# Five weight buffers at the start, a longer warm-up, and VectorE's order changed in a hybrid decoder layer

## The diff under test

- Pieces 3 and 4 get two more buffers, in the place where the values stand later. Pieces 5 to 7 then reuse the buffers of pieces 0 to 2, and the two extra ones are not used again. GpSimd's writing of ones in that place moves behind its window work.
- The two halves of piece 0 are issued by ScalarE, ahead of its table load. The loads `w_if` and `page_row` move from behind piece 0 to behind piece 2 and its window block.
- 22 warm-up multiplications in the place of 12; TensorE waits for each block of `xn` by itself in the first piece.
- VectorE: `split_gate_weights` comes behind `take("mq", 1)`; `take_gates(7)` and the copy to `v_tok` come behind `attend(0)`; the first copy of `ple` comes ahead of the sum of squares.
- End: VectorE squares the last block, the ScalarE table load comes behind the squares, and the result is scaled and stored in four parts, by SyncE and ScalarE by turns.

```diff
-WARM_UP = 12
+WARM_UP = 22
...
+EARLY = 2
+def before(p):
+    if p < RING + EARLY or FIRST_WIDE <= p < FIRST_WIDE + WIDE - RING:
+        return None
     if p < FIRST_WIDE:
+        return p - RING - EARLY if p < 2 * RING + EARLY else p - RING
+    return p - WIDE
...
         def weights(p):
-            return w[:, SLOT[p]] if SLOT[p] < RING else w_wide[:, SLOT[p] - RING]
+            if SLOT[p] < WIDE:
+                return w[:, SLOT[p]] if SLOT[p] < RING else w_wide[:, SLOT[p] - RING]
+            at = (SLOT[p] - WIDE) * TILES * P
+            return place_v[:, at:at + TILES * P].rearrange("p (t n) -> p t n", t=TILES)
...
-                for p in range(NP):
+                for p in range(1, NP):
                     load(p)
                     if p in WINDOW_AFTER:
                         load_window(WINDOW_AFTER.index(p))
-                    if p == 0:
+                    if p == 2:
                         sp.dma_start(w_if[:, :, :], io["w_if"]).then_inc(sem("w_if_in"), 16)
...
-                for half in range(2):
-                    rows = slice(half * KD // 2, (half + 1) * KD // 2)
-                    sp.wait_ge(sem("y_ready"), half + 1)
-                    sp.dma_start(io["y_own"][:, rows, :], y[:, rows, :]).then_inc(sem("stored"), 16)
+                for part in (0, 2):
+                    sp.wait_ge(sem("y_ready"), part + 1)
+                    sp.dma_start(io["y_own"][:, 2 * part:2 * part + 2, :], y[:, 2 * part:2 * part + 2, :]).then_inc(sem("stored"), 16)
...
                             for t, (tile, k) in enumerate(tiles):
+                                if p == 0 and b == 0:
+                                    pe.wait_ge(sem("xn_ready"), k + 1)
...
+                for done, tiles in ((sem("w_first"), slice(0, KD)), (w_landed[0], slice(KD, TILES))):
+                    sc.dma_start(w[:, 0, tiles], ...).then_inc(done, 16)
                 sc.preload_act_table_set(EXP_LN)
...
-                split_gate_weights()
                 dve.wait_ge(sem("x_rstd"), 1)
                 nc.vector.tensor_tensor(rstd_sq[:, :], rstd[:, :], rstd[:, :], ALU.mult)
                 take("mq", 0)
                 sum_window(0)
                 take("mq", 1)
+                split_gate_weights()
...
-                take_gates(7)
-                dve.wait_ge(sem("sv_turned"), 1)
-                nc.vector.tensor_copy(v_tok[:, NPRE, :], m0[:, :]).then_inc(sem("v_tok_ready"), 1)
...
                 attend(0)
+                take_gates(7)
+                dve.wait_ge(sem("sv_turned"), 1)
+                nc.vector.tensor_copy(v_tok[:, NPRE, :], m0[:, :]).then_inc(sem("v_tok_ready"), 1)
...
-                dve.wait_ge(sem("mlp_squared"), KD // 2)
-                sum_blocks(squares[:, :, 0:NT], sq_sum[:, 0:NT], sem("mlp_sq_summed"))
                 for g in range(KD // 2):
+                    if g == 1:
+                        dve.wait_ge(sem("mlp_squared"), KD // 2)
+                        sum_blocks(squares[:, :, 0:NT], sq_sum[:, 0:NT], sem("mlp_sq_summed"))
...
-                    if k == KD - 1:
-                        sc.preload_act_table_set(EXP_LN)
                     if k >= 1:
                         sc.wait_ge(sem("end_added"), k)
                         nc.scalar.activation(squares[:, k - 1, 0:NT], h[:, k - 1, OWN], ACT.Square).then_inc(sem("end_squared"), 1)
+                sc.preload_act_table_set(EXP_LN)
                 sc.wait_ge(sem("end_summed"), 1)
                 rms(rstd[:, 0:NT], m2[:, 0:NT], NT, -0.5, sem("end_rstd"))
+                for part in (1, 3):
+                    sc.wait_ge(sem("y_ready"), part + 1)
+                    sc.dma_start(io["y_own"][:, 2 * part:2 * part + 2, :], y[:, 2 * part:2 * part + 2, :]).then_inc(sem("stored"), 16)
...
+                dve.wait_ge(sem("end_added"), KD)
+                nc.vector.tensor_tensor(squares[:, KD - 1, 0:NT], h[:, KD - 1, OWN], h[:, KD - 1, OWN], ALU.mult).then_inc(sem("last_squared"), 1)
```

More of the change, by code:

```diff
@@ L128 @@
 FIRST_WIDE = PIECE["g", 10]
-def slot_of(p):
+EARLY = 2
+def before(p):
+    if p < RING + EARLY or FIRST_WIDE <= p < FIRST_WIDE + WIDE - RING:
+        return None
     if p < FIRST_WIDE:
[L134 to L140, removed]
+        return p - RING - EARLY if p < 2 * RING + EARLY else p - RING
+    return p - WIDE
+SLOT = []
+for _p in range(NP):
+    if before(_p) is not None:
+        SLOT.append(SLOT[before(_p)])
+    else:
+        SLOT.append(_p if _p < RING else WIDE + _p - RING if _p < RING + EARLY else RING + _p - FIRST_WIDE)
 LANDING = [16 * SLOT[:p + 1].count(SLOT[p]) for p in range(NP)]
@@ L275, in split_layer @@
         m0, m1, m2 = (ps(n, [P, 512]) for n in ("m0", "m1", "m2"))
-        w_landed = [sem(f"w_landed{r}") for r in range(WIDE)]
+        w_landed = [sem(f"w_landed{r}") for r in range(WIDE + EARLY)]
         acc_ready, acc_read, down_half = sem("acc_ready"), sem("acc_read"), sem("down_half")
@@ L301, in load @@
                 def load(p):
-                    if p >= FIRST_WIDE + WIDE - RING:
-                        sp.wait_ge(*used(p - WIDE))
-                    elif p == FIRST_WIDE:
+                    if p == FIRST_WIDE:
                         sp.wait_ge(pre_ready, WINDOW_END[-1])
[L306 to L310, removed]
-                    if p == 0:
-                        sp.dma_start(w[:, 0, 0:KD], io["w_pieces"][0][:, 0:KD * P].rearrange("p (t n) -> p t n", t=KD)).then_inc(sem("w_first"), 16)
-                        sp.dma_start(w[:, 0, KD:TILES], io["w_pieces"][0][:, KD * P:TILES * P].rearrange("p (t n) -> p t n", t=KD)).then_inc(w_landed[0], 16)
-                        return
+                    if before(p) is not None:
+                        sp.wait_ge(*used(before(p)))
+                        if ORDER[before(p)] in HEAVY_PIECES:
+                            sp.wait_ge(sem("w_split0"), HEAVY_PIECES.index(ORDER[before(p)]) + 1)
+                            sp.wait_ge(acc_ready, GROUP[ORDER[before(p)]] + 1)
                     sp.dma_start(weights(p), io["w_pieces"][p].rearrange("p (t n) -> p t n", t=TILES)).then_inc(w_landed[SLOT[p]], 16)
@@ L347, in _ @@
                 sp.dma_start(io["m_end"], m_end[0:1, :]).then_inc(sem("stored"), 16)
-                for half in range(2):
-                    rows = slice(half * KD // 2, (half + 1) * KD // 2)
-                    sp.wait_ge(sem("y_ready"), half + 1)
-                    sp.dma_start(io["y_own"][:, rows, :], y[:, rows, :]).then_inc(sem("stored"), 16)
-                sp.wait_ge(sem("stored"), 16 * 11)
+                for part in (0, 2):
+                    sp.wait_ge(sem("y_ready"), part + 1)
+                    sp.dma_start(io["y_own"][:, 2 * part:2 * part + 2, :], y[:, 2 * part:2 * part + 2, :]).then_inc(sem("stored"), 16)
+                sp.wait_ge(sem("stored"), 16 * 13)
             @block.gpsimd
@@ L382, in _ @@
                 pool.drain().then_inc(sem("consts"), 1)
-                nc.gpsimd.memset(mv_tok[:, :, :, P:V1], 1.0)
-                pool.drain().then_inc(sem("v_ones"), 1)
                 def split_weights(n):
@@ L390, in split_weights @@
                     pool.wait_ge(sem("w_rounded"), 2 * n + 2)
-                    nc.gpsimd.tensor_tensor(w_lo[:, KD:TILES, 0:P], w[:, p % RING, KD:TILES, :], w_hi[:, KD:TILES, 0:P].bitcast(F32),
+                    nc.gpsimd.tensor_tensor(w_lo[:, KD:TILES, 0:P], weights(p)[:, KD:TILES, :], w_hi[:, KD:TILES, 0:P].bitcast(F32),
                                             ALU.subtract).then_inc(sem("w_split1"), 1)
@@ L397, in _ @@
                     nc.gpsimd.tensor_tensor(x_lo[:, j], x_raw(j), x_hi[:, j].bitcast(F32), ALU.subtract).then_inc(sem("x_split"), 1)
+                pool.wait_ge(acc_ready, GROUP["mo", 1] + 1)
+                nc.gpsimd.memset(mv_tok[:, :, :, P:V1], 1.0)
+                pool.drain().then_inc(sem("v_ones"), 1)
                 def page_in(cache, place, j, landed):
@@ L525, in _ @@
                     nc.tensor.matmul(m1[:, 0:P], ones[:, :], ones[:, :], start=True, stop=True)
-                pe.wait_ge(sem("xn_ready"), 1)
                 piece("mq", 0)
@@ L770, in _ @@
                 for k in range(KD):
-                    pe.wait_ge(sem("end_squared"), k + 1)
+                    pe.wait_ge(*((sem("end_squared"), k + 1) if k < KD - 1 else (sem("last_squared"), 1)))
                     mm = nc.tensor.matmul(m2[:, 0:NT], ones[:, :], squares[:, k, 0:NT], start=(k == 0), stop=(k == KD - 1))
@@ L818, in take_block @@
                         nc.scalar.activation(v_tok[:, j, i * 2 * P:(i + 1) * 2 * P], pre[:, n % 2, 0:2 * P], ACT.Copy).then_inc(pre_read, 1)
+                for done, tiles in ((sem("w_first"), slice(0, KD)), (w_landed[0], slice(KD, TILES))):
+                    sc.dma_start(w[:, 0, tiles], io["w_pieces"][0][:, tiles.start * P:tiles.stop * P].rearrange("p (t n) -> p t n", t=KD)).then_inc(done, 16)
                 sc.preload_act_table_set(EXP_LN)
@@ L832, in round_weights @@
```

(29 more changed lines are left out.)

## The program it belongs to

```python
xn = rmsnorm(h, g_mix); proj = xn @ w_in           # mq mk mv mo mi mf cb cc cx sq sk sv gates
ym = sigmoid(mo) * mlstm(mq, mk, mv, mi, mf)       # state C, n, m
yc = cb * causal_conv3(cc * cx)
ys = stick_breaking(sq, keys, vals)                # scan over keys
pb = einsum(branches, w_branch)                    # three branches
h = h + einsum(sigmoid(gates) * pb, w_out)
u = rmsnorm(h, g_mlp) @ w_up
h = h + square(relu(u)) @ w_down
h = h + (p_l @ w_ple) * sigmoid(rmsnorm(h, g_ple) @ w_ple_gate)
y = rmsnorm(h, g_final)
```

## Baseline

| what | before |
|---|---|
| time, median of 3 | 531.31 us (531.11 to 531.31) |
| profiled execution | 532.1 us |
| span of its slowest core (core 3) | 530.3 us |
| spans of the 8 cores | 508.1, 508.5, 529.9, 530.3, 528.7, 529.0, 508.6, 508.7 us |
| mean granted TensorE clock of the 8 cores | 0.998, 0.993, 0.936, 0.935, 0.935, 0.937, 0.995, 0.991 |
| TensorE busy, core 3 | 516.2 us, 97% |
| VectorE, ScalarE, GpSimd busy, core 3 | 29%, 20%, 14% |
| moved by DMA, core 3 | 93.91 MB |

### One profiled run, no edit

How to read it: one execution, slowest core, us unless ns; L and a number is a source line. 1 busy time by engine, 2 the same in 40 slices (tenths; PEclk the granted TensorE clock), 3 DMA queues, 4 the chain that set the end, 5 groups by cost and what they waited for, 6 DMA issues and landing times.

```text
span 530.3 us, 9272 instructions; the slowest of 8 cores (508.1 to 530.3 us)
## 1 busy us (share of the span) xinstructions
PE 516.2 (97%) x4092; PEld 505.2 (95%) x4092; DVE 156.3 (29%) x398; ACT 106.2 (20%) x213; POOL 74.4 (14%) x69
## 2 busy tenths in 40 slices
PE   6999999999999999999999999999999999999995
PEld 6989999999999999898999998999999999999994
DVE  3485634502552021020302025434241111011144
ACT  1344410112122142121212123321000111000033
POOL 3063330101221024354501000000000000000000
PEclk8898888888888889999999999999999999999999
DMA  8996353720722306232322239556999999999951
GB/s 237 301 328 220 116 172 108 234 81 1 221 88 80 80 13 172 75 101 99 106 73 72 90 98 300 172 192 193 266 287 277 294 294 294 300 294 291 296 128 40
DMA packets 16396, 93.91 MB, mean 177 GB/s; under 512 B 3044, under 2 KB 3172, under 8 KB 6372
## 3 DMA queue, kind: packets, MB, share of 16 engines
q1 hardware_dynamic: 15076, 89.12, 56.0%
q0 software_dynamic: 1280, 4.20, 2.7%
HBM read 91.72 MB, written 1.60 MB: 176 GB/s over the span
## 4 chain that ended last, share of the span: by engine, by line
PE 93%; DMA 3%; DVE 2%; ACT 0%; issue 0%; SPq 0%; DVEq 0%; ACTq 0%
PE acc L514 53%; PE pre L492 25%; PE pre L475 7%; DMA w_sb<-w_pieces 3%; PE m L716 1%; PE pre L696 1%; PE pre L629 1%; PE m L706 1%; DVE left_sb L1339 0%; PE m L567 0%; DVE sq_sum_sb L1003 0%; PE m L521 0%; ACT L975 0%; DVE prob_sb L1343 0%; PE m L605 0%; PE m L611 0%
## 5 line engine op out<-in xcount | busy, mean ns | idle before, releaser
L514 PE MATMUL acc<-place_n_sb,w_sb 128*128 128x129 f32 (+1 forms) x1056 | 135.7, 293 | 5.2 <-DMA w_sb<-w_pieces 5.0
L514 PEld LDWEIGHTS acc<-place_n_sb,w_sb 128*128 128x128 f32 x1056 | 133.1, 209 | 5.9 <-issue 4.0
L492 PE MATMUL pre<-w_hi_sb,x_hi_sb 128*128 128x256 f32 (+1 forms) x336 | 100.9, 300 | 0.0
L492 PE MATMUL pre<-w_lo_sb,x_hi_sb 128*128 128x256 f32 (+1 forms) x336 | 99.7, 297 | 0.0
L492 PE MATMUL pre<-w_hi_sb,x_lo_sb 128*128 128x256 f32 (+1 forms) x336 | 99.7, 297 | 0.0
L492 PEld LDWEIGHTS pre<-w_hi_sb,x_hi_sb 128*128 128x128 f32 x336 | 70.2, 209 | 0.4 <-POOL x_lo_sb L397 0.3
L492 PEld LDWEIGHTS pre<-w_hi_sb,x_lo_sb 128*128 128x128 f32 x336 | 70.3, 209 | 0.0
L492 PEld LDWEIGHTS pre<-w_lo_sb,x_hi_sb 128*128 128x128 f32 x336 | 70.2, 209 | 0.0
L391 POOL TENSOR_TENSOR w_lo_sb<-w_sb,w_hi_sb 128x1024 fp32r<-128x1024 f32 x8 | 19.5, 2437 | 153.0 <-ACT w_hi_sb L833 153.0
L514 PE MATMUL acc<-place_a_sb,w_sb 128*128 128x129 f32 x352 | 40.1, 274 | 0.0
L514 PEld LDWEIGHTS acc<-place_a_sb,w_sb 128*128 128x128 f32 x352 | 39.7, 191 | 0.0
(11 more groups left out here) (276 smaller groups left out, 528.1 us busy)
## 6 DMA issues: line engine op xcount, KB each, us to landing
w_sb<-w_pieces SPq DMA_DIRECT2D x53, 1024.0 KB, 6.7
w_wide_sb<-w_pieces SPq DMA_DIRECT2D x25, 1024.0 KB, 6.7
place_g_sb<-x_pre SPq DMA_DIRECT2D x5, 512.0 KB, 8.9
w_sb<-w_pieces SPq DMA_DIRECT2D x2, 512.0 KB, 8.3
place_k_sb<-x_pre SPq DMA_DIRECT2D x2, 512.0 KB, 10.8
h_sb<-x_own SPq DMA_DIRECT2D x1, 524.0 KB, 3.5
y_own<-place_n_sb SPq DMA_DIRECT2D x2, 258.0 KB
k_own<-own_sk_sb SPq DMA_DIRECT2D x1, 258.0 KB
```

The costliest lines, as they stand in the source:

```text
L492: mm = nc.tensor.matmul(pre[:, n % 2, 0:2 * c].rearrange("p (b c) -> p b c", b=2), xp[:, j, k, :], wp[:, k:k + KD + 1:KD, 0:c], start=(k = ...
L514: mm = nc.tensor.matmul(acc[:, g % ACC, b * n:(b + 1) * n], weights(p)[:, tile, :], x, start=(starts and t == 0), stop=(ends and t == len( ...
```

## On the chip

Change in run time: -3.9%.

| what | before | after |
|---|---|---|
| time of the executions | 531.11 to 531.31 us (four) | 509.42 to 511.25 us (four) and 556.6 us (two) |
| ratio after / before | | 0.9608, 95% interval 0.9578 to 0.9638 |
| span of the slowest core of the profiled execution | 530.3 us | 507.7 us (all cores: 504.8 to 507.7) |
| granted TensorE clock | 0.991 to 0.998 on four cores, 0.935 to 0.937 on cores 2 to 5 | 0.993 to 0.999 on all eight |
| TensorE busy, slowest core | 516.2 us | 496.2 us |

The ratio leaves out the two executions at 556.6 us, in which two or four cores were granted 0.87 to 0.93.

A forecast was written before the change was run, and what follows sets the result against it. The prediction took TensorE, 97% busy, to bound the kernel, with wins only in the first 34 us, two joints and the tail: 3.0 + 0.7 + 0.2 + 0.8 = 4.7 us, so 526.6 us, range 523.5 to 529.8.

The forecast's parts named there:

- The clock as a risk to the slower side only: Whole run: busier first 30 us may lower the granted clock; 0.01 less costs about 5 us, 532.5 us; slower 0.05.
- Piece 4 and the first window block 3 us earlier: Start: with five buffers piece 4 is issued at once and lands about 3 us earlier; the first window block follows.
- the dip to 213: Start: load rate falling to 213 to 293 GB/s near 18 us, in a queue otherwise nearly full at about 340 GB/s.
- 7.2 MB: Start: bytes that must come ahead of piece 4, so it was expected about 3 us earlier, not 9.
- Ten more warm-ups give back up to 2.8 us: Start: they fill TensorE's 3.86 us wait for piece 0, whose 32 cold multiplications need 6.65 us, later 3.84.
- The attention joint, 0.7 us: Attention: VectorE's scan starts earlier, but TensorE had another piece to run meanwhile; about 0.7 us won.
- The joint at the sum of squares, 0.2 us: Sum of squares (1.96 us): the second copy of `ple` still comes behind it and `up 0` needs it; 0.2 us.
- 0.5 us for the table load: End: the 1.28 us table load now runs beside VectorE's square and TensorE's sums, not ahead of the last square; 0.5 us.
- 0.3 us for the stores: End: smaller last stores from two queues save 0.3 us.
- 1.7 us were booked: Behind the start: the forecast's terms of 0.7 and 0.2 us for the joints and 0.8 us for the end.
- The 3.0 us of the start: Start: the sum's term for piece 4 coming earlier, said to last because TensorE has no gap behind it.

The follow-up runs named there:

- the start alone: Kernel before with the change's edits up to 30 us, 12 warm-ups, joints and end as before: 528.45 us in the first group; ratio 0.9604 in the third.

## Review

### Why the prediction was wrong

The prediction was 526.6 us, by 4.7 us of saved waiting, with a range of 523.5 to 529.8 us. The measured ratio of 0.9608 is over 20 us, four times as much and outside the range. That the kernel came out faster, as forecast, is no credit to the forecast's mechanism: saved waiting is worth 0.8 us of it.

**The main cause of the outcome** is the granted clock. In the profiled execution of the kernel before, four cores ran at 0.81 of full speed for about 159 us, and the slowest core sets the time: 374 multiplications in 50 us there against 429 on the cores at 1.00, 530 us against 508 us. The changed kernel mostly escapes that. What spares it is the new issues at the start: with the issues alone (piece 0 from ScalarE, the small loads later, and with them TensorE's wait for each block of `xn` and the later split of the gate weights) the kernel took 511.65 to 513.44 us in all six executions. With the two further buffers alone it took 532.05 to 533.40 us in six of eight, and the kernel before beside them 532 us and more in all eleven. Counted over the result and all later runs in which long stretches appeared, the kernel before and the one with only two more buffers were without any in 6 of 46 executions. The four kernels with the new issues (the changed one, the changed one with 12 warm-ups, the start alone, the issues alone) were without any in 37 of 43. Without long stretches on either side, the whole change is worth 0.15% (ratio 0.9985, interval 0.9971 to 0.9999).

The gain is tied to that manner of granting the clock. In another set of runs all cores had short stretches at 0.81 all through the program, in the kernel before as in four variants of it. There the kernel before took 528.85 us by the median, the one with the new start and 12 warm-ups 528.45, and the whole change with 12 warm-ups 527.84.

Point by point:

- **The clock as a risk to the slower side only: this step failed, and it failed the prediction.** It said that a busier start might be granted less, at 5 us for each 0.01. The table of the kernel before already had four cores at 508 us and a clock of 0.99 beside four at 530 us and 0.935. The 22 us between them hung on the clock alone, and the prediction took them as fixed. A second case with a time of about 509 us and a chance of its own was owed. The price was too high as well: from 0.935 (530.3 us) to 0.993 (508.5 us) it is 3.8 us for each 0.01. And 526.6 us with 5 us more is 531.6, not the 532.5 stated.
- **Piece 4 and the first window block 3 us earlier: wrong.** The mean over the cores at full clock is 28.53 us for taking up piece 4 in the changed kernel and 28.68 us before, and 32.36 and 32.49 us for the first window block. The late cores are later than before: core 1 takes up piece 4 at 29.52 us in the place of 28.68, core 4 at 30.07. With the two buffers alone it was 28.97 to 30.41 us. The DMA view (the rate in 40 slices of 1.75 us) of core 1 before and then of core 1 after shows why:

```profile
GB/s 0 280 181 94 262 398 389 370 323 272 353 337 337 339 330 335 351 346 321 316 321 300 295 342 309 321 47 206 342 61 0 257 323 19 19 267 304 23 0 23
```

```profile
GB/s 0 119 215 107 241 380 417 358 311 321 297 331 321 302 346 363 370 311 379 332 328 356 304 349 295 377 37 42 374 192 0 94 403 103 0 89 412 112 0 0
```

  The engines moved about 340 GB/s from 9 us on in both, with one slice at 272; the dip to 213 that the prediction wanted to fill belonged to core 3. Summed over the slices, about 8.3 MB had been moved in either kernel by the time piece 4 was there, not 7.2 MB. The loads up to and with piece 4 add up to 7.4 MB, so loads issued behind it took part of the rate. An earlier issue had little to win. On this, the Trainium skill, "DMA: Bandwidth & Descriptors", section "Rules for kernel authors", says that spreading transfers over the queues of several engines gives no bandwidth, as all run on the same DMA engines; the trace agrees, with the first five slices adding up to 1.2 MB after against 1.4 MB before.
- **Ten more warm-ups give back up to 2.8 us: it came about on five cores and did not last.** The sum had no term for it beside the 3 us of piece 4. The warm-ups now end at 8.3 us. But on core 1 the input, issued beside piece 0, lands at 9.3 us in the place of 5.0, and its parameters at 11.0, so TensorE waits another 3.11 us and the first piece is as slow as before, at a granted clock of 0.50 from 13 to 15 us. The row of core 1 of the changed kernel; core 1 before has 5.45 us too:

```profile
11.44 5.45 PE L521 MATMUL acc<-place_n_sb,w_sb 128*128 128x129 f32 x32 [3.11 <-DVE place_n_sb L1018]
```

  So it went on cores 1, 2 and 4. On the other five the wait was 0.80 to 1.83 us, the clock stayed at 1.00 and half of the first piece took 2.02 us. TensorE then waited 1.0 to 2.0 us, taken together, for the weights of pieces 3 and 4. The mean over the eight cores for taking up piece 4 was 28.53 us with 22 warm-ups and 28.73 with 12, and the time of the changed kernel was the same with either (ratios 0.9985 and 0.9988 to the kernel before).
- **The attention joint, 0.7 us: right, and a little more.** The transposition of the attention weights that waited 0.75 us for the scan no longer waits; core 1 goes from 0.84 us behind its time before to 0.08 us ahead of it over this joint. From the first window block to the last addition of `out` all full-clock cores are 0.9 to 1.0 us shorter.
- **The joint at the sum of squares, 0.2 us: mis-sized.** From the last addition of `out` to the token sums took 8.01 us (366.41 to 374.42) and takes 7.51 us (366.28 to 373.79). TensorE now multiplies all 32 tiles of `ple` in one row where it had done 24 and waited 0.64 us for the copy; the 0.2 us counted only part of that.
- **The end, 0.5 us for the table load: right; 0.3 us for the stores: wrong.** From the last token sums of the gate stage to the final scaling took 14.89 us and takes 14.36 us. From the scaling to the end of the span core 1 took 4.6 us (503.91 to 508.5) and takes 5.0 us (502.74 to 507.7), but that differs from core to core: 4.40 to 4.75 us on the full-clock cores before and 4.28 to 4.96 us after, 4.57 and 4.54 us on the mean. Four stores from two queues won nothing where 0.3 us were booked.
- **What this adds up to.** Behind the start 1.7 us were booked and about 2.0 us were won. The 3.0 us of the start did not come. The latest first window block began at 32.79 us before and at 33.89 us after, so the start gave 1.1 us of the gain back there, and some 0.8 us are left for the launch.

What stays open is how the issues act on the clock. One reading fits part of the profiles and is not shown. The clock falls on both cores of a pair (0 and 1, 2 and 3, ...) at once. In the kernel before and the one with the buffers alone, which have long stretches often, the first window block starts within 0.06 to 0.75 us on the two cores of a pair, by each core's own zero. With the new issues it starts 1.2 to 2.75 us apart in 17 of the 20 pairs profiled where long stretches were the manner, as the input lands at different times. If it is the two cores stepping up together that trips the limit, setting them apart avoids it. Three things speak against so simple a rule. In the one profile with long stretches, the pair most in step (cores 6 and 7, 0.06 us apart) kept its clock. There the clock fell about 4 us ahead of the first window block on cores 4 and 5, and within about 1 us after it on cores 2 and 3. And in the runs with short stretches the pairs of the two kernels with the new issues were 0.9 to 2.8 us apart and lost the clock all the same. The start of a core against its partner is not in the traces, and a kernel that delays one core of each pair was not tried. Of the edits in the issues alone it was not tried which one matters: the engine of piece 0, the place of the small loads, the waits for each block of `xn` or the later split of the gate weights.

### What to carry to other kernels

Before summing saved waits, look at the span and granted clock of every core: where some run at 0.81 and others at 1.00, a part of the time hangs on the clock, either way, and a forecast needs a case for each. Compare two kernels over all cores at the same clock to see what an edit does as work; here a difference of 21 us held 0.8 us of it on the slowest core and 2.2 us on the mean one, and only the slowest counts. A gain in clock may not repeat: where the clock was lost in short stretches, the same edits gained nothing to speak of. Where the queue already moved about 340 GB/s, more buffers brought a load no sooner, and a second issuing engine took from the load that was needed first.

### What the runs showed of the hardware

- The granted clock of 0.81 came to pairs of cores, in one piece of about 159 us, or on all cores in stretches of 4 to 15 us, spread over the whole span. At 0.81 the work between the first window block and the last addition of `out` took 354.2 to 354.7 us, at 1.00 it took 333.9 us. The same kernel took 531.3 us in one manner and 528.9 us in the other, so times of such a kernel can be compared only beside each other.
- The Trainium skill, "TensorE: Matmul & The Clock Gate", Part 1, tells of a peak-current limit that takes a whole die to 13/16 of the full clock under dense multiplication by several of its cores, and advises to reckon with that clock for all cores. The level agrees with the 0.81 seen here. Its reach does not: cores 2 and 3 ran at 0.81 while 0 and 1, of the same die, ran at 1.00 with the same work, and with the changed kernel all eight stood at 0.993 to 0.999. The measurement decides.
- The input of 524 KB, issued first by SyncE, landed 4.1 us after its issue on core 1 when the weights were issued behind it on the same queue, and 8.4 us after it when ScalarE issued a megabyte of weights at the same time.
